# The retention gate's projection as a second seven-product block pair in the third layer

### What does this kernel compute?

```python
def second_block(x, norm1_w, w_in, ...):
    h = rmsnorm(x, norm1_w[l])
    proj = h @ w_in[l]
    rq, rk, rv, rg, mq, mk, mv, ga, gb = jnp.split(proj, split_points, axis=-1)
    ...
    ret = jax.nn.silu(rg) * retention(rq, rk, rv)      # rg: 1024 columns
    a = ret @ w_ret_out[l]
    ...
    mix = jax.nn.sigmoid(ga) * a + jax.nn.sigmoid(gb) * b   # ga: 1024 columns
    x = x + mix @ w_o[l]
```

### What does the change do?

The retention gate (rg, chunks c = 7 and 8, steps j = 14 to 17) is computed as a block pair too, in front of that of the first gate; its seven products replace four units (48 matmuls to a chunk before). Helpers that served one pair take its number q (0: retention gate, 1: first gate). TensorE's products of the second pair, and the transposes at j = 16 and 17, the scores and the outputs stay at their steps. The weight sums of pair 0 are made at j = 11 to 13, those of pair 1 at j = 15, 16 and 18, as before, where VectorE now has pair 0's combinations (u2, c12, c22) as well. ScalarE's copies of the transposed queries and keys come at the end of its steps 16 and 17. The diff's core:

```diff
-    P2_PAIR = 9
+    P2_PAIRS = (7, 9)
...
+        GP_S1, GP_HELD12, GP_HELD22 = ([t1[:, m * 512:(m + 1) * 512] for t1 in GP_XT1] for m in (0, 1, 3))
+        GP_GATE = r_gate, gate_a
...
+        GP_C11, GP_C12, GP_C2 = 2, 3, (1, 0)
...
```

ScalarE:

```diff
+            def gp_first(q):
+                gp_done(q, 1)
+                act.wait_ge(low_ready, U_GP[q][5] + 1)
+                nc.scalar.activation(GP_S1[q], bank(GP_C11), ACT.Copy, scale=x_ratio).then_inc(s1_ready, 1)
+                split_high(U_GP[q][2])
+
+            def gp_fifth(q):
+                gp_done(q, 5)
+                nc.scalar.activation(GP_HELD22[q], bank(GP_C12), ACT.Copy, scale=r1).then_inc(s5_ready, 1)
+                split_high(U_GP[q][3])
+
+            def gp_seventh(q):
+                act.wait_ge(gp_t3_in, 32 * (q + 1))
+                block_high(U_GP[q][7], GP_X12[q])
+                act.wait_ge(u2_ready, gate_pairs_done(q))
+                nc.scalar.activation(GP_HELD12[q], bank(GP_C2[q]), ACT.Copy, scale=r1).then_inc(u2_copied, 1)
...
+            def gp_fourth(q):
+                act.wait_ge(gp_t_ready, sums_of(q, 3))
+                block_high(U_GP[q][4], GP_XT2)
+                gp_done(q, 2)
+                if q:
+                    act.wait_ge(low_ready, U_GP[q][7] + 1)
+                gp_gate(q, 0, 0, bank(GP_C11), r0)
+                act.wait_ge(c12_ready, gate_pairs_done(q))
+                gp_gate(q, 0, 1, GP_HELD12[q], 1.0)
+
+            def gp_c22_gate(q):
+                act.wait_ge(c22_ready, gate_pairs_done(q))
+                gp_gate(q, 1, 1, GP_HELD22[q], 1.0)
+
+            def gp_c21_gate(q):
+                gp_done(q, 4)
+                gp_gate(q, 1, 0, bank(GP_C2[q]), r1)
...
+                if j == 14:
+                    gp_first(0)
+                    pair_T(1, MOBA_T[j])
+                    continue
+                if j == 15:
+                    gp_fifth(0)
+                    for i in MOBA_PV[j]:
+                        softmax_out(1, i)
+                    gp_seventh(0)
+                    continue
+                if j == 16:
+                    gp_fourth(0)
+                    split_high(U_GP[1][1])
+                    act.wait_ge(low_ready, U_GP[0][7] + 1)
+                    rope_T(0)
+                    continue
+                if j == 17:
+                    gp_c22_gate(0)
+                    gp_t1_high(1)
+                    gp_c21_gate(0)
+                    gp_t2_high(1)
+                    rope_T(1)
...
```

VectorE:

```diff
+            def gp_t1(q):
+                b11 = gp_raw(q, 1)
+                dve.wait_ge(gp_b12_in, 32 * (q + 1))
+                nc.vector.tensor_tensor(GP_XT1[q], GP_X12[q], b11, ALU.subtract).then_inc(gp_t_ready, 1)
+
+            def gp_t2(q):
+                b22 = gp_raw(q, 3)
+                dve.wait_ge(gp_t_ready, sums_of(q, 1))
+                if q:
+                    dve.wait_ge(low_ready, U_GP[0][4] + 1)
+                nc.vector.tensor_tensor(GP_XT2, b22, GP_XT1[q], ALU.add).then_inc(gp_t_ready, 1)
+
+            def gp_t4(q):
+                b21 = gp_raw(q, 2)
+                dve.wait_ge(low_ready, U_GP[q][6] + 1)
+                nc.vector.tensor_tensor(GP_XT2, b21, GP_XT2, ALU.subtract).then_inc(gp_t_ready, 1)
+
+            def gp_u2(q):
+                gp_done(q, 6)
+                dve.wait_ge(s1_ready, gate_pairs_done(q))
+                nc.vector.tensor_tensor(bank(GP_C2[q]), bank(GP_C2[q]), GP_S1[q], ALU.add).then_inc(u2_ready, 1)
+
+            def gp_c12(q):
+                gp_done(q, 3)
+                dve.wait_ge(u2_copied, gate_pairs_done(q))
+                nc.vector.scalar_tensor_tensor(out=GP_HELD12[q], in0=bank(GP_C12), scalar=r1, in1=GP_HELD12[q], op0=ALU.mult, op1=ALU.add
+                                               ).then_inc(c12_ready, 1)
+
+            def gp_c22(q):
+                gp_done(q, 7)
+                dve.wait_ge(s5_ready, gate_pairs_done(q))
...
+                if j == 14:
+                    split_low(U_GP[0][2])
+                    split_low(U_GP[0][3])
+                    continue
+                if j == 15:
+                    gp_u2(0)
+                    for i in MOBA_PV[j]:
+                        softmax_out(1, i)
+                    block_low(U_GP[0][7], GP_X12[0])
+                    gp_t1(1)
+                    continue
+                if j == 16:
+                    gp_c12(0)
+                    block_low(U_GP[0][4], GP_XT2)
+                    gp_t2(1)
+                    split_low(U_GP[1][1])
+                    continue
+                if j == 17:
+                    gp_c22(0)
+                    block_low(U_GP[1][5], GP_XT1[1])
+                    block_low(U_GP[1][6], GP_XT2)
...
+                    block_low(U_GP[0][5], GP_XT1[0])
+                elif j == 13:
+                    block_low(U_GP[0][6], GP_XT2)
+                    gp_t4(0)
                 else:
                     split_low(p2_unit(j) + 3)
+                if j == 11:
+                    gp_t1(0)
...
```

TensorE:

```diff
+            def gp_products(q, step, mid):
+
+                c2 = GP_C2[q]
                 if step == 0:
-                    pe.wait_ge(rg_ready, 1)
-                    ga_product(1, GA_C11, *ga_x(0, 0), True, False)
-                    pe.wait_ge(rg_ready, 2)
+                    pe.wait_ge(*GP_FREE[q][0])
+                    gp_product(q, 1, GP_C11, *gp_x(0, 0), True, False)
+                    pe.wait_ge(*GP_FREE[q][1])
                     pe.wait_ge(mx_low, 2)
-                    ga_product(5, GA_C12, *ga_sum(1, 1), True, False)
+                    gp_product(q, 5, GP_C12, *gp_sum(1, 1), True, False)
                 elif step == 1:
-                    pe.wait_ge(rg_ready, 3)
-                    ga_product(6, GA_C2, *ga_sum(0, 0), True, False)
-                    pe.wait_ge(ga_s1_ready, 1)
-                    ga_product(2, GA_C11, *ga_x(0, 1), False, True)
+                    pe.wait_ge(*GP_FREE[q][2])
+                    gp_product(q, 6, c2, *gp_sum(0, 0), True, False)
+                    mid()
+                    pe.wait_ge(s1_ready, gate_pairs_done(q))
+                    gp_product(q, 2, GP_C11, *gp_x(0, 1), False, True)
                 elif step == 2:
-                    pe.wait_ge(ga_s5_ready, 1)
-                    ga_product(3, GA_C12, *ga_sum(0, 1), False, True)
-                    pe.wait_ge(ga_u2_copied, 1)
-                    ga_product(7, GA_C2, *ga_sum(1, 0), False, True)
+                    pe.wait_ge(s5_ready, gate_pairs_done(q))
+                    gp_product(q, 3, GP_C12, *gp_sum(0, 1), False, True)
+                    pe.wait_ge(u2_copied, gate_pairs_done(q))
+                    gp_product(q, 7, c2, *gp_sum(1, 0), False, True)
                 else:
-                    pe.wait_ge(ga_c22_ready, 1)
-                    ga_product(4, GA_C2, *ga_x(1, 1), False, True)
-
-            GA_FREED = ((gates_ready, 1), (ga_c12_ready, 1)), ((gates_ready, 4), (rg_ready, 4))
+                    pe.wait_ge(c22_ready, gate_pairs_done(q))
+                    gp_product(q, 4, c2, *gp_x(1, 1), False, True)
...
-                if 0 <= c - P2_PAIR < 2:
-                    ga_products(j - 2 * P2_PAIR)
-                elif c > P2_PAIR:
+                if 7 <= c < 11:
+                    q = (c - 7) // 2
+                    gp_products(q, j - 2 * P2_PAIRS[q], mid)
```

More of the change, by code:

```diff
@@ L202, in program @@
     for c, col in enumerate(P2_COLS):
-        if c == P2_PAIR:
+        if c in P2_PAIRS:
             U_P2.append(add_pair(W2, col, P2_COLS[c + 1]))
         else:
-            U_P2.append(None if c == P2_PAIR + 1 else add_wide(W2, col))
-    U_GA = {i: U_P2[P2_PAIR] + m for m, i in enumerate(PAIR_ORDER)}
-    GA_COLS = P2_COLS[P2_PAIR], P2_COLS[P2_PAIR + 1]
+            U_P2.append(None if c - 1 in P2_PAIRS else add_wide(W2, col))
+    U_GP = [{i: U_P2[c] + m for m, i in enumerate(PAIR_ORDER)} for c in P2_PAIRS]
     U_MOBA = add_tall(w_moba_out_2[0], range(2))
@@ L359, in program @@
         m_v = blocks(take(NT * 512), NT)
-        GA_XT1, GA_XT2 = arena[:, 0:UNIT], arena[:, take.at:take.at + UNIT]
+        GP_XT2 = arena[:, take.at:take.at + UNIT]
         m_sq = blocks(take(NT * 512), NT)
         m_tok = blocks(take(NT * 512), NT)
-        GA_X12 = arena[:, take.at:take.at + UNIT]
+        ga_block = arena[:, take.at:take.at + UNIT]
         gate_a = blocks(take(NT * D), NT)
@@ L366, in program @@
         m_kT = gate_a[:, 1, :].rearrange("p (j t) -> p j t", j=4)
+        GP_X12 = arena[:, take.at:take.at + UNIT], ga_block
         gate_b = blocks(take(NT * D), NT)
@@ L372, in program @@
         m_x = arena[:, take.at:take.at + UNIT].rearrange("p (k n) -> p k n", k=KD)
+        GP_XT1 = arena[:, take.at:take.at + UNIT], arena[:, 0:UNIT]
         r_gate = blocks(take(NT * D), NT)
-        ga_s1, ga_C12, ga_C22 = (GA_XT1[:, m * 512:(m + 1) * 512] for m in range(3))
+        GP_S1, GP_HELD12, GP_HELD22 = ([t1[:, m * 512:(m + 1) * 512] for t1 in GP_XT1] for m in (0, 1, 3))
```

(153 more changed lines are left out.)

16 lines of the change are left out of this document (5 added, 11 removed).

### What does the profiler show before the change?

One profiled execution on the slowest core, in us unless ns is written; L12 is line 12 of the kernel. 1 busy time (PEld: TensorE's weight loads), 2 busy tenths in 40 slices (PEclk: granted clock), 3 DMA queues, 4 the chain that ended last, 5 costly groups with the idle time before them and its releaser, 6 DMA issues.

```text
span 953.0 us, 11785 instructions
## 1 busy us (share of the span) xinstructions
PE 945.2 (99%) x4589; PEld 780.4 (82%) x4589; DVE 790.1 (83%) x816; ACT 585.3 (61%) x622; POOL 81.0 (8%) x87
## 2 busy tenths in 40 slices
PE   8999999999999999999999999999999999999998
PEld 7878888888888888888888888888888888888887
DVE  5988999989865777999989887965885779998995
ACT  6566676576565755676666666565744456665672
POOL 3611101101000000101101021001010001101010
DMA  8646898785464536879786365457255485987751
GB/s 306 258 133 210 243 302 228 204 282 133 154 222 133 165 101 220 243 246 251 210 279 162 113 219 181 171 181 218 94 199 194 168 270 140 316 236 209 250 133 45
DMA packets 125704, 191.13 MB, mean 201 GB/s; under 512 B 7240, under 2 KB 87248, under 8 KB 125648
## 3 DMA queue, kind: packets, MB, share of 16 engines
q1 hardware_dynamic: 110992, 172.73, 54.0%
q0 software_dynamic: 14496, 17.57, 10.5%
q10 hardware_dynamic: 160, 0.07, 0.0%
HBM read 189.29 MB, written 1.05 MB: 200 GB/s over the span
## 4 chain that ended last, share of the span: by engine, by line
PE 99%; ACT 0%; DMA 0%; issue 0%; DVE 0%; ACTq 0%
PE psum L2109 28%; PE psum L2110 27%; PE psum L2114 27%; PE psum L2225 4%; PE psum L2102 2%; PE psum L2104 2%; PE psum L2103 2%; PE psum L2242 1%; PE psum L2590 1%; PE psum L2621 1%; PE psum L2266 0%; PE psum L2425 0%; ACT arena L909 0%; DMA gains<-in_norm_mix_g 0%; PE psum L2637 0%; PE psum L2248 0%
## 5 line engine op out<-in xcount | busy, mean ns | idle before, releaser
L1385 DVE TENSOR_TENSOR low<-raw,high 128x2048 fp32r<-128x2048 f32 (+1 forms) x109 | 245.2, 2251 | 63.0 <-ACT high L837 62.8
L837 ACT ACTIVATE high<-raw 128x2048 fp32r<-128x2048 f32 (+1 forms) x112 | 211.5, 1890 | 78.6 <-PE psum L2114 71.8
L2109 PE MATMUL psum<-high,xh 128*128 128x512 f32 x644 | 256.3, 398 | 0.1
L2110 PE MATMUL psum<-high,xl 128*128 128x512 f32 x644 | 251.3, 390 | 0.0
L842 ACT ACTIVATE high<-arena 128x2048 fp32r<-128x2048 f32 x88 | 168.7, 1917 | 74.6 <-PE psum L2114 71.2
L1391 DVE TENSOR_TENSOR low<-arena,high 128x2048 fp32r<-128x2048 f32 x88 | 200.4, 2283 | 11.1 <-ACT high L842 11.1
L2114 PE MATMUL psum<-low,xh 128*128 128x512 f32 x644 | 167.9, 391 | 0.0
L2109 PEld LDWEIGHTS psum<-high,xh 128*128 128x128 f32 x644 | 121.0, 188 | 26.4 <-issue 1.2
L2114 PEld LDWEIGHTS psum<-low,xh 128*128 128x128 f32 x644 | 120.5, 188 | 25.3 <-issue 0.3
L2110 PEld LDWEIGHTS psum<-high,xl 128*128 128x128 f32 x644 | 121.1, 188 | 23.8
L2109 PE MATMUL psum<-high,mh 128*128 128x512 f32 x256 | 102.5, 400 | 0.0
(11 more groups left out here) (237 smaller groups left out, 1081.2 us busy)
## 6 DMA issues: line engine op xcount, KB each, us to landing
raw<-in_ffn_w SPq DMA_DIRECT2D x68, 512.0 KB, 6.4
arena<-in_ffn_w SPq DMA_DIRECT2D x64, 512.0 KB, 7.0
raw<-in_w_in SPq DMA_DIRECT2D x50, 512.0 KB, 4.6
raw<-in_od_w_qkv SPq DMA_DIRECT2D x24, 512.0 KB, 4.7
raw<-in_w_ffn_down SPq DMA_DIRECT2D x22, 512.0 KB, 6.5
arena<-in_ffn_w POOLq DMA_DIRECT2D x16, 512.0 KB, 7.5
arena<-in_w_ffn_gate SPq DMA_DIRECT2D x16, 512.0 KB, 6.4
arena<-in_w_ffn_up SPq DMA_DIRECT2D x16, 512.0 KB, 8.2
```

The costliest lines, as they stand in the source:

```text
L837: nc.scalar.activation(high[:, n % RING, 0:cols], raw[:, r, 0:cols], ACT.Copy).then_inc(high_ready, 1)
L1385: nc.vector.tensor_tensor(low[:, n % RING, 0:cols], raw[:, RING_AT[n] % RING, 0:cols], high[:, n % RING, 0:cols].bitcast(F32), ALU.subtrac ...
L2109: nc.tensor.matmul(out, sh, wh, start=start, stop=False, skip_group_check=True)
L2110: nc.tensor.matmul(out, sl, wh, start=False, stop=False, skip_group_check=True)
```

### What were the times without the change?

| | |
|---|---|
| time, median of 3 | 955.27 us (955.11 to 955.39) |
| the profiled execution | 954.79 us, span 953.0 us |
| TensorE matmul (PE) | busy 945.2 us, 99% |
| VectorE (DVE) | busy 790.1 us, 83% |
| ScalarE (ACT) | busy 585.3 us, 61% |
| DMA | 191.13 MB, mean 201 GB/s |
| chain that ended last | PE 99% |
| granted clock | 1.00 |

### Faster or slower?

The kernel now needs 1.0% more time.

The changed kernel takes 965.11 us (963.86 to 965.85), the kernel before 955.25 us in the same comparison: ratio 1.0103, 95% interval 1.009 to 1.0115. It is 9.9 us slower, where 2.7 us were forecast, and lies above the range of 955.8 to 960.4 us. The profiled execution took 963.86 us, its span is 962.1 us.

The account below looks back on a forecast made before the run. The prediction took TensorE to bound the kernel: -2.7 us for one product removed and +5.4 us for the wait for c22 sum to +2.7 us, 958.0 us, range 955.8 to 960.4.

Parts of the forecast that it names:

- What it removes: On TensorE's path, seven products (84 matmuls) replace two plain chunks (96 matmuls), one product of twelve matmuls less: -2.72 us.
- Where the loss would come: At the end of the new pair, TensorE's product 4 must wait for c22, late in VectorE's fixed-order list: +5.4 us.
- The run from c12's start to c22's end: VectorE's list in the new pair: c12 0.75, low 4 2.28, T2 2.29, low part 2.28, c22 0.74, with handovers 8.6 us.
- The wait: TensorE's wait for c22 at product 4 of the new pair: 4.2 us, up to 6.5 us, taken as +5.4 us.
- The lateness of VectorE: VectorE may start c12 late, since T1 of pair 1 (2.29 us) stands right in front of it.
- most of that fits beside TensorE: Most of VectorE's added weight sums, low parts and combinations runs beside TensorE, except at the end of the new pair.
- the eight transposes between products 7 and 4: On TensorE, eight transposes of 128 columns take about 1.7 us, putting product 4 about 4.4 us after product 3.
- The other side: VectorE finishes T1 and the second T2 early, c22 comes in time, only the removed product counts: 952.6 us; faster 0.08.

### Why was the prediction wrong?

The change was forecast at 958.0 us (955.8 to 960.4), slower by 2.7 us, and took 965.11 us, slower by 9.9 us. The direction and the place of the loss were right; the wait was put too small, and the clock was left out.

**The main cause, stated outright.** The changed kernel is slower because TensorE stands still for 8.2 us before the last product (product 4) of the new pair (the retention gate's seven products), for a combination of earlier products (c22) that VectorE comes to late, and because its granted clock falls to 0.50 in that wait, so that product 4 takes 5.14 us instead of 2.72 us. Two things make the wait. VectorE's own list puts two long operations for the second pair in front of c22, a sum of weight blocks (T2) and the low remainder of a block (low 1), 4.6 us together: with c22 moved ahead of them the wait was 3.6 us and the kernel took 959.04 us. And VectorE is late by 3.5 us when it comes to the combination before (c12), from the weight sums that it makes from 634 us on: 2.2 us are the second pair's sum T1, directly in front of c12 (with T1 and T2 moved behind, 1.2 us of lateness were left), and the rest is a backlog from before. With all six sums cut to 64 of 2048 columns it was not late at all, the wait was 3.1 us (the list's order still held c22 back), and the kernel took 957.03 us. With both, c22 moved ahead and the sums cut, the kernel took 952.67 us against 955.16 us before, so nothing else of more than 0.2 us holds the new pair. The kernels with cut sums compute wrong values; they only show what the sums cost.

**What it removes: right.** One product of twelve matmuls less was put at 2.72 us. With both causes of the wait away, the gain measured 2.5 us.

**Where the loss would come: right.** It was forecast that c22 stands too far back in VectorE's list and that product 4 waits for it. The run from c12's start to c22's end was put at 8.6 us and took 8.2 us.

**The wait: mis-sized.** It was put at 5.4 us, 4.2 to 6.5 us, and was 8.2 us. Two terms failed. The lateness of VectorE was taken from the one sum, T1 of the second pair, in front of c12, as 0 to 2.3 us, and about half of that was taken; it was 3.5 us. T1 was priced rightly at its upper end (2.2 us). The step that failed is that nothing was put down for VectorE being behind before T1, by "most of that fits beside TensorE": it had 26.3 us of work in the 28.9 us up to the wait, where the kernel before had 19.1 us. It was already behind at the combination before c12 (u2): the product that this needs (product 6) was through at 650.3 us and u2 ran at 655.35, with the sums cut at 651.84. The other term is the eight transposes between products 7 and 4, put at 1.7 us by half the time of a 256-column matmul; they took 1.0 us up to the last one's end, so TensorE came to product 4 3.8 us after the start of product 7 and not 4.4 us.

**The clock: a term that was left out.** The prediction had no price for what follows the wait. Product 4 ran 2.4 us longer at a granted clock of 0.51, which is 1.2 GHz. With the wait filled by 34 matmuls whose result nobody uses, the clock stayed at 1.00, product 4 took 2.86 us, and the kernel, with more work, was faster: 962.20 us. By the Trainium skill, TensorE: Matmul & The Clock Gate, "What's actually happening", the array runs at 1.2 GHz after idleness and goes back to 2.4 GHz after activity; this trace agrees, with 0.88 and then 0.50 during the wait and 1.00 behind product 4.

**The sum by the trace.** -2.7 (product) + 8.2 (wait for c22) + 2.4 (clock, with 0.1 us of a restart in it) + 0.7 (two waits at the new pair's product 5, 0.55 and 0.16 us) = +8.6 us, against +9.1 us between the two spans. The rest of about 0.5 us lies at product 5 too: from the transposes that begin at 633.95 us to those that begin at 646.78 us TensorE took 12.83 us, and 11.57 us in the kernel with both edits, 1.26 us more of which the two waits are 0.7 us. The median of all executions lies 1.2 us over the profiled one, at the same mean clock of 0.994; where those 1.2 us go wasn't looked into.

**The other side: priced right, held unlikely.** "c22 comes in time, so only the removed product counts: 952.6 us" is what the kernel does once both causes are gone: 952.67 us. But the sums can't be cut in a kernel that computes the reference. With the full sums, the two orders that were tried took 959.04 us (c22 moved ahead) and 958.58 us (the second pair's sums moved back as well), which the noise doesn't separate, and both are still slower than before (ratios 1.0038 and 1.0035): the second order spreads the backlog (waits of 1.3, 0.9, 0.6 and 0.5 us), and does not pay it.

### What carries over to other kernels?

Work that is added to an engine off the critical path is not judged by its busy share over the kernel (83% before, 84% after) but by adding up its list over the stretch that ends at each handover, from as far back as the engine is caught up: here 27 us before the wait. In an engine that works in order, a short operation that the critical engine waits for belongs ahead of long ones that nobody wants yet; that took the move of one line and was worth about 6 us. And where a wait of TensorE is forecast, price what follows it at half clock as well: here that was 2.3 us behind a wait of 8.2 us, and about 1.6 us, in seven executions of ten, behind one of 3.1 us.

### What was not expected of the hardware?

- The kernel alone does not decide whether the clock falls. With the sums cut short (a wait of 3.1 us in the profiled execution) seven executions out of ten took 1.6 us more, at a mean clock of 0.998, than the three at 1.000. With c22 moved ahead the profiled execution had a wait of 3.6 us and kept its clock at 1.00, and three others of the same kernel did not. In the changed kernel, with its 8.2 us, it fell in all four executions. With the second pair's sums moved back as well, and no wait there over 1.3 us, it stayed at 1.00 in all five.
- The fall can come behind the wait: with the sums cut short the granted clock was 1.00 up to the end of the 3.1 us, 0.73 in the 2.6 us behind it and 0.50 in the next 1.7 us, while TensorE was busy; product 4 took 4.32 us. In the changed kernel it fell within the wait.
- Matmuls without use, in the wait, paid: 34 of 512 columns took the kernel from ratio 1.0103 to 1.0074.
- Eight float32 transposes of 128 columns followed each other at 0.11 us each, 1.0 us up to the end of the last, where a float32 matmul of 256 columns takes 0.42 us, so the transposes were about half of what the matmuls suggest.
